# Two small halves of the mixer's first projection units, made by GpSimd in place of VectorE

## The diff under test

The small halves of the units with numbers 4 and 5 (the fifth and sixth, counted from 0) are no longer made by VectorE within `dt_dve` and after it. GpSimd makes them, after its part of the start of the program and before `cs_t` of the first group. For each it waits for the unit's large half and for the small half before it. VectorE waits for both ahead of its own subtraction of unit 6.

```diff
@@ dt_dve
             nc.vector.scalar_tensor_tensor(t_w[:], t_v[:], -1.0, t_v[:], ALU.mult, ALU.min).then_inc(dt_in, 1)
-            split_lo_dve(dve, MIX, 4)
             take_unit(dve, MIX, 2, 2, ug_s, SSM_T, 1)
             dve.wait_ge(dt_exp, 1)
@@ mix_dve
             if first:
                 dt_dve(dve)
-                split_lo_dve(dve, MIX, 5)
                 acs_dve(dve)
@@ mix_dve
             if first:
+                dve.wait_ge(lo_made, 6)
                 split_lo_dve(dve, MIX, 6)
@@ gpsimd
             boundary_pool(pool, 0, MIX)
+            for j in (4, 5):
+                pool.wait_ge(hi_made, j + 1)
+                pool.wait_ge(lo_made, j)
+                nc.gpsimd.tensor_tensor(w_lo[:, j % 2, 0:KC * P], raw[:, j % 2, 0:KC * P],
+                                        w_hi[:, j % 2, 0:KC * P].bitcast(F32), ALU.subtract).then_inc(lo_made, 1)
             scale_c(pool, 0)
```

## The program it belongs to

```python
def mamba2_mixer(u, w_in, conv_w, conv_b, dt_bias, A_log, D_skip, norm_g, w_out):
    proj = jnp.einsum('bsd,de->bse', u, w_in)
    z, xBC, dt = jnp.split(proj, [D_INNER, D_INNER + SSM_CONV_DIM], axis=-1)
    xBC = jax.nn.silu(causal_dwconv(xBC, conv_w, conv_b))
    ...
    dt = jax.nn.softplus(dt.astype(f32) + dt_bias.astype(f32))
    A = -jnp.exp(A_log.astype(f32))
    y = ssd_chunked(xs * dt[..., None], dt * A, Bm, Cm)   # cumulative sums of dt * A, chunks of 128
    ...
```

## Baseline

| what | value |
|---|---|
| median of 3 runs | 1422.06 us (1421.97 to 1422.57) |
| the profiled execution's own time | 1422.02 us |
| its span in the trace | 1420.2 us |
| TensorE (PE) busy | 1405.7 us, 99% of the span |
| VectorE (DVE) busy | 1003.5 us, 71% |
| ScalarE (ACT) busy | 623.9 us, 44% |
| GpSimd (POOL) busy | 112.3 us, 8% |
| chain of waits, share of PE / DVE | 94% / 3% |

### Profiler output for the unedited kernel

The page is one execution under the profiler, slowest core; times in us unless marked ns, Lnnn a source line. Parts: engine busy times, 40 slices in busy tenths (PEclk is TensorE's granted clock), DMA queues, the critical chain, the costliest instruction groups (busy, mean ns, idle before and its releaser), DMA issues.

```text
span 1420.2 us, 21794 instructions
## 1 busy us (share of the span) xinstructions
PE 1405.7 (99%) x7550; PEld 1184.2 (83%) x7550; DVE 1003.5 (71%) x1510; ACT 623.9 (44%) x1068; POOL 112.3 (8%) x84
## 2 busy tenths in 40 slices
PE   8999999999999999999999999999999999999997
PEld 7888888888889888888888977778798888888887
DVE  6988888889437888888622676768488888887123
ACT  6666556557344323232322446566653322333221
POOL 0000000000110000000011023232110000000111
PEclk9999999999999999999999999999999999999999
DMA  4443333332231222323324112121312323233331
GB/s 175 171 144 124 144 123 114 135 143 77 90 134 34 101 97 95 102 90 108 108 91 145 38 55 81 60 74 59 112 37 89 104 89 103 90 108 102 102 102 60
DMA packets 37445, 142.34 MB, mean 100 GB/s; under 512 B 4176, under 2 KB 6352, under 8 KB 35344
## 3 DMA queue, kind: packets, MB, share of 16 engines
q1 hardware_dynamic: 37392, 141.63, 29.0%
HBM read 139.38 MB, written 2.23 MB: 100 GB/s over the span
## 4 chain that ended last, share of the span: by engine, by line
PE 94%; DVE 3%; issue 1%; DMA 1%; ACT 1%; SPq 0%; POOL 0%; POOLq 0%; ACTq 0%
PE bank L471 21%; PE bank L473 20%; PE bank L472 20%; PE b_x L471 7%; PE b_x L473 7%; PE b_x L472 7%; PE b_norm L1652 1%; PE b_y L1073 1%; PE b_y L471 1%; PE b_y L472 1%; PE b_y L473 1%; DVE hn_lo L815 1%; PE b_x L1085 1%; PE b_y L1076 1%; DVE mbuf L820 1%
## 5 line engine op out<-in xcount | busy, mean ns | idle before, releaser
L419 ACT ACTIVATE w_hi<-raw 128x1024 fp32r<-128x1024 f32 (+1 forms) x201 | 222.8, 1109 | 401.3 <-PE bank L473 286.4
L434 DVE TENSOR_TENSOR w_lo<-raw,w_hi 128x1024 fp32r<-128x1024 f32 (+1 forms) x181 | 234.1, 1294 | 230.8 <-ACT w_hi L419 230.8
L471 PE MATMUL bank<-hn_hi,w_hi 128*128 128x512 f32 x848 | 337.4, 398 | 1.0 <-DVE hn_lo L796 0.7
L473 PE MATMUL bank<-hn_hi,w_lo 128*128 128x512 f32 x848 | 331.3, 391 | 0.0
L472 PE MATMUL bank<-hn_lo,w_hi 128*128 128x512 f32 x848 | 330.8, 390 | 0.0
L471 PEld LDWEIGHTS bank<-hn_hi,w_hi 128*128 128x128 f32 x848 | 159.6, 188 | 41.8 <-issue 6.4
L473 PEld LDWEIGHTS bank<-hn_hi,w_lo 128*128 128x128 f32 x848 | 159.6, 188 | 34.1
L472 PEld LDWEIGHTS bank<-hn_lo,w_hi 128*128 128x128 f32 x848 | 159.8, 188 | 31.8
L471 PE MATMUL bank<-h_hi,w_hi 128*128 128x512 f32 (+1 forms) x352 | 127.9, 363 | 0.0
L473 PE MATMUL bank<-h_hi,w_lo 128*128 128x512 f32 (+1 forms) x352 | 127.6, 362 | 0.0
L472 PE MATMUL bank<-h_lo,w_hi 128*128 128x512 f32 (+1 forms) x352 | 127.6, 362 | 0.0
(11 more groups left out here) (323 smaller groups left out, 2427.5 us busy)
## 6 DMA issues: line engine op xcount, KB each, us to landing
raw<-w_up SPq DMA_DIRECT2D x80, 512.0 KB, 3.2
raw<-w_mix SPq DMA_DIRECT2D x48, 512.0 KB, 3.3
raw<-w_dn SPq DMA_DIRECT2D x32, 704.0 KB, 4.0
raw<-w_qkv SPq DMA_DIRECT2D x20, 512.0 KB, 3.2
acs_bc<-scratch SPq DMA_DIRECT2D x8, 1024.0 KB, 5.6
ecs_bc<-scratch SPq DMA_DIRECT2D x8, 1024.0 KB, 4.6
raw<-w_sout SPq DMA_DIRECT2D x16, 512.0 KB, 3.2
first_raw<-w_up SPq DMA_DIRECT2D x8, 512.0 KB, 6.3
```

The source lines that it names most:

```text
L419: nc.scalar.activation(halves_of(ph, j if own else rep, own or first and j < 4)[0], raw_of(ph, rep, first and j < 4), ACT.Copy).then_inc(h ...
L434: nc.vector.tensor_tensor(lo, raw_of(ph, rep, first), hi.bitcast(F32), ALU.subtract).then_inc(lo_made, 1)
L471: nc.tensor.matmul(acc[:], wh, hi, start=first, stop=False)
L473: return nc.tensor.matmul(acc[:], wl, hi, start=False, stop=last)
```

## A guess before measuring

TensorE was taken as the bound, busy 99% of the span; VectorE's removed subtractions and GpSimd's added ones summed to 0, give or take half a microsecond. Forecast 1422.0 us, 8 times in 10 between 1421.0 and 1423.4.

## Measured

Change in run time: +0.32%.

| | median | runs | lowest to highest |
|---|---|---|---|
| before | 1422.01 us | 8 | 1421.24 to 1423.22 |
| after | 1426.2 us | 8 | 1425.04 to 1430.21 |

The ratio is 1.0032, with a 95% interval of 1.0022 to 1.0042: the change makes the kernel about 4.2 us slower. The profiled execution of after has a span of 1423.8 us, against 1420.2 us before. That is 3.6 us more. Its TensorE was half a microsecond ahead in the first 22 us, which varies from execution to execution (the root of the first norm on ScalarE starts at 21.86 us, against 22.39), so behind that point it lost 4.1 us.

What follows compares the result with a forecast made beforehand.

Steps and rivals of the forecast that it cites:

- That the removed subtractions bring nothing: First group, VectorE: of 2.44 us of subtractions removed, nearly nothing reaches the running sums, later convolutions or TensorE.
- That the small halves come in time: GpSimd: sixth unit's small half at about 38.2 us, about 1.9 us before TensorE loads its weights; fifth has more room.
- The sum is 0: Whole kernel: the change's effects add up to 0, give or take half a microsecond; chance within 0.2%: 0.90.
- The slower side: GpSimd and VectorE block each other in SBUF; TensorE waits some 3 us; about 1425 us; chance over 0.2% slower 0.06.

## Afterwards

### Why the prediction was wrong

The main cause: a VectorE operation that takes both operands from SBUF, or a tensor-scalar operation from SBUF to SBUF, that starts while GpSimd's subtraction reads SBUF, is held until about the end of that subtraction. Two operations on the way to the step sizes were held, by 1.91 - 0.55 = 1.36 us and 2.31 - 0.23 = 2.08 us. TensorE, which transposes the step sizes within the fifth unit, went on 2.82 us late (2.66 us of it show as idle time), and ran its next nine matmuls in 3.70 us in place of 2.16 because its granted clock was down at 0.50. That is 4.4 us, of which some 0.4 came back later; the medians differ by 4.2. With the same work on GpSimd, but VectorE's running values moved to PSUM, the kernel took 1421.8 us against 1422.0 before.

- **That the removed subtractions bring nothing: right.** The forecast was that the first only leaves VectorE waiting longer for the exponential and the second for TensorE's transposes. After the change these waits are 1.19 and 0.78 us, and no later step of that work begins sooner.
- **That the small halves come in time: right.** The sixth unit's was forecast for about 38.2 us and was there at 37.81. TensorE was late for that unit for another reason.
- **"The sum is 0": the step that failed.** It counted GpSimd's operation by its own 2.41 us and took every VectorE row at its duration of before, as if the two engines ran independently. The missing term was the hold on VectorE. The chain of step sizes had only 0.66 us to spare: it ended at 37.58 + 0.29 = 37.87, and TensorE came to its transposes at 38.53. So TensorE had to come 1.36 + 2.08 - 0.66 = 2.78 us late, and 2.82 was measured. With the fifth unit alone on GpSimd it was 0.73 us late and the kernel took 1423.1 us; with the sixth alone 1.54 us and 1423.3 us.
- **The slower side: the place was right, the mechanism half, and the weight far too small.** It was named as the two engines holding each other up in SBUF with about 1425 us, but it had the subtraction on GpSimd stretched beyond 4.4 us. GpSimd's took 2.39 and 2.49 us; it is VectorE's operations that were stretched. The time it named, with some 3 us of waiting in the fifth and sixth units, came near the measured wait, but without the clock. A chance of 0.06 was too low, as the trace of before already held the evidence (below).
- **The clock was left out.** The wait of 2.66 us was followed by a granted clock at the 1.2 GHz level; waits of 0.58 and 1.38 us in the runs with one unit each were not. This is why the two halves of the change cost 1.1 and 1.25 us alone but 4.2 together: each half alone is first taken up by the chain's spare 0.66 us, which the two together have only once, and neither alone brings the clock down (1.54 us). With most of the idle time filled with matmuls of no use the clock stayed at 1.00, and the kernel took 1424.8 us.

The kernel before already showed the hold, on the very operation whose 2.41 us the prediction used. In the second mixer GpSimd makes 20 small halves, and in five of eight heads one starts just ahead of a VectorE operation with two SBUF inputs (`pr` and `at`). That operation then takes 2.91 or 2.92 us. In the other three heads it takes 0.75, twice with GpSimd idle and once with VectorE first; that time GpSimd's subtraction took 2.89 us:

```profile
846.77 0.75 DVE L1787 SCALAR_TENSOR_TENSOR at<-pr,cf,at 128x512 f32<-128x512 f32 x1
...
846.86 2.89 POOL L425 TENSOR_TENSOR w_lo<-raw,w_hi 128x1024 fp32r<-128x1024 f32 x1 [5.44 <-ACT w_hi L419]
...
868.16 2.38 POOL L425 TENSOR_TENSOR w_lo<-raw,w_hi 128x1024 fp32r<-128x1024 f32 x1 [7.91 <-ACT w_hi L419]
...
868.20 2.91 DVE L1787 SCALAR_TENSOR_TENSOR at<-pr,cf,at 128x512 f32<-128x512 f32 x1
```

There TensorE was busy throughout (6.00 of the 6 us from 866), so none of its waits showed it. The hold stands also where GpSimd makes `cs_t`; in the kernel before:

```profile
55.05 3.49 POOL L1270 TENSOR_TENSOR cs_t<-cT,ecs_bc 128x1536 f32<-128x1536 f32 x1 [51.84 <-ACT cT L1188]
...
56.57 1.29 DVE L1431 TENSOR_TENSOR xdt<-b_x,dt_tok 128x512 f32<-128x512 f32 x2 [0.94 <-PE b_x L1097]
57.78 0.90 DVE L1428 TENSOR_TENSOR wdec<-wdec,dt_tok 128x128 f32<-128x128 f32 x1
...
60.06 1.56 PE L1085 MATMUL b_x<-xdd,btok 128*128 128x256 f32 x6
```

The last of these operations in the kernel after:

```profile
63.72 1.46 PE L1085 MATMUL b_x<-xdd,btok 128*128 128x256 f32 x6
```

GpSimd ends at 58.54. The product of `wdec` and `dt_tok`, both in SBUF, takes 0.90 us and ends at 58.68, while other tensor-tensor operations of its size take 0.28 or 0.29 us. The two products with `b_x`, which lies in PSUM, run beside the same GpSimd operation in 1.29 us, as long as the two that follow GpSimd's end. Here the hold costs a little: the products with `xdd`, made next from `wdec`, start on TensorE 0.50 us behind the matmul ahead of them in place of 0.23. After the change `cs_t` has ended before `wdec` is made, that product takes 0.28 us, and TensorE starts 0.23 us behind; with the six products themselves that gives back the 0.4 us. With the fifth unit alone on GpSimd the product of `wdec` took 1.12 us and TensorE started 0.72 us behind, which adds to its 0.73 us.

The Trainium skill, "SBUF — State Buffer", section "Who interferes with whom", states this rule: VectorE and GpSimd share one pair of ports into SBUF, as an exclusive lock for a whole instruction. VectorE needs it for an operation with two SBUF inputs against a GpSimd operation that reads SBUF, and for copies and tensor-scalar operations in its two-port mode. The traces agree: 2.31 us in place of 0.23 for a tensor-scalar from SBUF to SBUF, 4.07 in place of 1.93 for six steps with two SBUF inputs, and 1.97 for the same six steps with one input and the output in PSUM. Which mode the tensor-scalar operation ran in, no view here shows.

### What to carry to other kernels

Work moved from VectorE to GpSimd is not free for VectorE: look at which of its operations would run at that time, and whether they take all operands from SBUF. Each such meeting can hold VectorE for most of the GpSimd operation (here 1.36 to 2.17 us of 2.4), and it counts where a chain with little room to spare is held. Look in the trace of before for a VectorE operation of unusual length that ends just behind one of GpSimd; it stands as busy time, and no view of waits names it. A running value in PSUM, if a bank is free, took the loss away here.

### What the runs showed of the hardware

- Writing to PSUM has a price for the tensor-scalar operations: 0.29 us in place of 0.23 for 128x128, beside GpSimd and without it. For 128x512 it was 0.81 in place of 0.55, measured once and beside GpSimd, so that a part of it may be GpSimd's. For the scalar-tensor-tensor steps it has next to none (2.34 against 2.33 us for three of 128x512).
- The granted clock of TensorE fell to 0.50 behind an idle time of 2.66 us and was back at 1.00 some 4 us after TensorE had begun again; it stayed at 1.00 behind idle times of 0.58 and 1.38 us.
- The hold goes the other way too: where VectorE's operation with two SBUF inputs started 0.09 us ahead, GpSimd's subtraction took 2.89 us in place of some 2.4 and VectorE's its usual 0.75. With the change GpSimd's second subtraction started 0.05 us behind a VectorE product of an SBUF tensor with itself and took 2.49 us. In these meetings it is the engine that starts second that is held; no run was made to isolate it.
